# Who tells SyncE that a weight slab is free: a drain of TensorE, or the semaphore of the slab's last matmul

**Trace summary.** How to read it: one execution, slowest core, us unless ns; L and a number is a source line. 1 busy time by engine, 2 the same in 40 slices (tenths; PEclk the granted TensorE clock), 3 DMA queues, 4 the chain that set the end, 5 groups by cost and what they waited for, 6 DMA issues and landing times.

```text
span 2255.3 us, 30110 instructions
## 1 busy us (share of the span) xinstructions
PE 1964.5 (87%) x12745; PEld 1071.2 (47%) x12745; DVE 783.0 (35%) x1742; ACT 433.0 (19%) x1095; POOL 26.8 (1%) x52
## 2 busy tenths in 40 slices
PE   7999999999988989889999876677676799999997
PEld 4444544455444434335768531233332347564755
DVE  2587765344121221241364412100110235333533
ACT  2122711013111111021341111000000222222222
POOL 3000000000000000000000000000000000000000
PEclk9999999999999999999999997889998999999999
DMA  9544325416999999992328489999999833333320
GB/s 292 204 163 156 113 107 203 176 42 253 384 422 423 423 422 422 422 403 89 127 102 294 179 360 422 423 416 416 415 415 419 329 112 113 110 115 112 113 84 19
DMA packets 133827, 575.93 MB, mean 255 GB/s; under 512 B 7448, under 2 KB 16128, under 8 KB 92736
## 3 DMA queue, kind: packets, MB, share of 16 engines
q1 hardware_dynamic: 129312, 556.82, 62.3%
q0 software_dynamic: 3872, 17.00, 2.3%
q10 hardware_dynamic: 512, 0.19, 0.0%
HBM read 572.93 MB, written 1.05 MB: 255 GB/s over the span
## 4 chain that ended last, share of the span: by engine, by line
PE 57%; DMA 18%; issue 8%; PEld 6%; DVE 5%; ACT 2%; PEldq 2%; SPq 0%; DVEq 0%; ACTq 0%
DMA ring<-w_up_e 13%; PE ps L834 10%; PE ps L1194 6%; PE ps L1284 5%; PE ps L1004 4%; PE ps L850 4%; PE ps L1292 3%; PEld ps L1228 3%; PE ps L1426 2%; PE ps L823 2%; DMA ring<-w_xkv 2%; PEldq L763 2%; PE ps L1228 2%; DMA ring<-w_down_e 2%; PE ps L529 1%
## 5 line engine op out<-in xcount | busy, mean ns | idle before, releaser
L1194 PE MATMUL ps<-ring,reg_bc 128*32 128x512 f32 x2896 | 374.8, 654 | 124.9 <-DMA ring<-w_up_e 117.0
L1194 PEld LDWEIGHTS ps<-ring,reg_bc 128*32 128x32 f32 x2896 | 89.7, 115 | 388.2 <-DMA ring<-w_up_e 202.2
L834 PE MATMUL ps<-reg_a,ring 128*128 128x512 f32 (+1 forms) x768 | 255.0, 489 | 3.3 <-issue 3.3
L834 PEld LDWEIGHTS ps<-reg_a,ring 128*128 128x128 f32 x768 | 143.5, 190 | 102.4 <-issue 91.6
L2404 DVE TENSOR_TENSOR xall<-xall,ps 128x512 f32<-128x512 f32 x48 | 32.8, 687 | 444.7 <-PE ps L1160 444.7
L2447 DVE TENSOR_TENSOR reg_a<-ps,reg_e 32x256 f32<-32x256 f32 x192 | 80.7, 420 | 201.1 <-PE ps L1228 198.6
L1284 PE MATMUL ps<-ring,reg_a 128*128 128x512 f32 (+2 forms) x448 | 142.7, 474 | 2.6 <-issue 2.3
L1779 ACT ACTIVATE reg_bc<-ps 128x512 f32<-128x512 f32 x47 | 28.1, 597 | 553.1 <-PE ps L1194 553.1
L1228 PE MATMUL ps<-ring,reg_bc 128*32 128x256 f32 x2048 | 117.5, 381 | 16.1 <-issue 14.7
L823 PE MATMUL ps<-ring,reg_a 128*128 128x512 f32 (+1 forms) x288 | 112.8, 547 | 1.9 <-issue 1.5
L1284 PEld LDWEIGHTS ps<-ring,reg_a 128*128 128x128 f32 x448 | 74.1, 191 | 65.0 <-issue 63.5
(11 more groups left out here) (378 smaller groups left out, 2305.0 us busy)
## 6 DMA issues: line engine op xcount, KB each, us to landing
ring<-w_down_e SPq DMA_DIRECT2D x64, 2048.0 KB, 14.6
ring<-w_gate_e SPq DMA_DIRECT2D x123, 1024.0 KB, 11.2
ring<-w_up_e SPq DMA_DIRECT2D x123, 1024.0 KB, 13.8
ring<-w_in SPq DMA_DIRECT2D x34, 2048.0 KB, 9.3
ring<-w_ada SPq DMA_DIRECT2D x24, 2048.0 KB, 11.2
ring<-w_out SPq DMA_DIRECT2D x8, 2048.0 KB, 8.7
ring<-w_xkv SPq DMA_DIRECT2D x8, 1024.0 KB, 15.1
ring<-w_br_global SPq DMA_DIRECT2D x4, 1024.0 KB, 8.9
```

Source lines behind the costliest of these rows:

```text
L834: mm = pe.matmul(ps[j][:, 0:n], w[:, k, j * P:(j + 1) * P], HT[:, k, 0:n], start=(k == 0), stop=(k == KC - 1))
L1194: mm = pe.matmul(ps[s][32 * j:32 * j + 32, :], XGT[l][:, e // 4, s, 2 * q + k, e % 4 * CAP:(e % 4 + 1) * CAP], w[j // 2][:, k, (j % 2) * C ...
```

**Starting point.**

| | before |
|---|---|
| time, median of 3 runs | 2257.84 us (2257.4 to 2259.53) |
| profiled execution: its time | 2257.13 us |
| profiled execution: span | 2255.3 us |
| mean granted TensorE clock | 0.968 of full speed |
| TensorE matmul (PE) busy | 1964.5 us, 87% |
| TensorE weight load (PEld) busy | 1071.2 us, 47% |
| VectorE busy | 783.0 us, 35% |
| ScalarE busy | 433.0 us, 19% |
| SyncE waits released by the drain's line | 1894.5 us in 242 waits |

**Task.**

```python
for l in range(2):                                  # first block
    mod = silu(c) @ w_ada[l] + b_ada[l]             # (1024 -> 6144), also for c_ctx
    h = modulate(rms_norm(x, norm1_g[l]), sh1, sc1)
    z = h @ w_in[l]                                 # fourier, global and window q k v, 3 gates
    f, og, ow = fourier_mix(z), global_attention(z), window_attention(z)
    g = sigmoid(gate columns of z)
    y = (g0 * (f @ w_br_fourier[l]) + g1 * (og @ w_br_global[l]) + g2 * (ow @ w_br_window[l])) @ w_out[l]
    x = x + g1_ * y
    h = modulate(rms_norm(x, norm2_g[l]), sh2, sc2)
    aff = softmax(h @ w_router[l]); top_aff, top_idx = top_k(aff.T, 32)   # 16 experts
    xg = h[top_idx]
    o = (silu(xg @ w_gate_e[l]) * (xg @ w_up_e[l])) @ w_down_e[l] * top_aff
    x = x + g2 * scatter_add(o, top_idx)
for l in range(2):                                  # second block
    x = x + (moba, differential and stick-breaking attention of rms_norm(x) @ w_in_2[l]) @ w_out_2[l]
    x = x + cross_attention(rms_norm(x) @ w_xq_2[l], mem_n @ w_xkv_2[l]) @ w_xo_2[l]
return rms_norm(x, final_norm_g_2)
```

**Modification.** The last matmul of an expert part that had no semaphore of its own now increments `slab_used` itself. For every other slab SyncE waits for the semaphore that the slab's last group increments anyway, and all drains are gone.

```diff
     slab_used = sem("slab_used")
 
+    def freed_by_itself(p):
+
+        return p[0] == "expert" and p[2] % 6 in (0, 1, 2, 4)
+
     def slab_freed(i):
 
-        if released_by_vector(plan[i]):
-            n = 12 * plan[i][1] + plan[i][2]
-            return at(f"ada_folded@{n // 12}", n + 1 - max(ADA_FOLDED, n // 12 * 12))
-        return slab_used, sum(not released_by_vector(p) for p in plan[:i + 1])
+        kind, l, s = plan[i]
+        if freed_by_itself(plan[i]):
+            return slab_used, sum(freed_by_itself(p) for p in plan[:i + 1])
+        if kind == "ada":
+            n = 12 * l + s
+            if n >= ADA_FOLDED:
+                return at(f"ada_folded@{l}", n + 1 - max(ADA_FOLDED, 12 * l))
+            return at("ada_mm@0", ada_place(0, s) + 1)
+        if kind == "qkv":
+            return at("qkv@1_mm1", 1) if l and s == 0 else at(f"qkv@{l}_mm3", s if l else s + 1)
+        if kind == "gate":
+            return at(f"gate@{l}_mm3", s + 1)
+        if kind == "branch":
+            return at(f"br@{l}", 12 * (s + 1))
+        if kind == "out":
+            return out_ready(l, s, 1, "mm")
+        if kind == "expert":
+            return at(f"{'up_done' if s % 6 == 3 else 'down'}@{l}", (s // 6 + 1) * (2 - l))
+        if kind == "xkv":
+            return at("mem_side", 8 * l + 2 * s + 2)
+        if kind == "xo":
+            return at(f"xo_mm@{l}", 2)
+        name = {"in2": ("G01", "G11", "H2", "G31", "G41", "S3", "V61", "H5"), "out2": ("O01", "O11"), "xq": ("Q1",)}[kind][s]
+        bank, n = BANK_OF[name]
+        return at(f"lin_mm{bank}@{l}", n)
...
-        def last_release(pe):
-            pe.drain().then_inc(slab_used, 1)
...
                 for j in range(4):
                     gate_group(l, b, j, tokens)
                     ada_step(l, (b, j))
                     for m in heads_at(l, b, j):
                         turn_heads(l, m)
-                last_release(pe)
...
                         if q == 3:
                             mm.then_inc(sem(f"up_done@{l}"), 1)
-                    if not early:
-                        last_release(pe)
+                    if not early and q < 3:
+                        mm.then_inc(slab_used, 1)
...
                         if q == 1:
                             mm.then_inc(sem(f"down@{l}"), 1)
-                    last_release(pe)
+                    if q == 0:
+                        mm.then_inc(slab_used, 1)
```

More of the change, by code:

```diff
@@ L732, in ada_step, with ada_product @@
                 ada_sum(product)
-        def ada_product(n, b=6, held=False):
+        def ada_product(n, b=6):
             l, s = divmod(n, 12)
@@ L746, in ada_product @@
             mm.then_inc(sem(f"ada_mm@{l}"), 1)
-            if not held:
-                last_release(pe)
         def ada_turn(n, b=7):
@@ L905, in mixer @@
                 first_part(1, 0, 4)
-                ada_product(1, held=True)
+                ada_product(1)
                 first_part(2, 0, 4)
                 ada_turn(1)
-                ada_product(3, held=True)
+                ada_product(3)
                 first_part(3, 0, 2)
@@ L920, in mixer @@
                     first_part(t, 6, 8)
-                for slab in range(3):
-                    last_release(pe)
             else:
```

**Forecast.** The weight stream was taken to bound the expert stretches, TensorE the mixers and second block. 36 x 0.43 = 15.5 us there plus up to 1 us in the experts, some absorbed by waits, gave 2243 us, range 2236 to 2250.

**Effect.** New time over old: 0.9874, so faster.

| | before | after |
|---|---|---|
| time, median | 2258.69 us (4 runs, 2257.4 to 2260.32) | 2229.84 us (4 runs, 2228.1 to 2231.98) |
| ratio to before | | 0.9874, 95% interval 0.9862 to 0.9886 |
| profiled execution: span | 2255.3 us | 2226.2 us |
| mean granted TensorE clock | 0.968 | 0.962 |
| TensorE matmul (PE) busy | 1964.5 us | 1947.9 us |

The kernel became 28.9 us faster. In a later set of runs, on one chip with the kernel before, the same changed kernel took 2231.49 us against 2256.59 us: ratio 0.9882 (0.9864 to 0.9901), 25.1 us.

The account below looks back on a forecast made before the run.

Parts of the forecast that it names:

- By the program order I keep 36.: Mixers and second block: of 54 drains there, 36 count, the others almost free or ahead of waits; 36 x 0.43 = 15.5 us.
- A drain costs 0.43 us: At a counted drain between two slabs' matmul groups: 0.26 us of gap plus 0.17 us of lost overlap.
- Up to 1 us for the experts, since the DMA queue is full.: Expert stretches, 195 drains: slabs handed back earlier only stand longer in a full queue; start and last drains give up to 1 us.
- Time saved ahead of an expert stage is kept.: Ahead of expert stretches: saved time is kept, since the weight stream restarts when TensorE frees slabs; no separate size.
- SyncE adds nothing.: SyncE's waits for slabs: they name the same group's end and stay in the same order, so 0 us.
- TensorE would be granted a lower clock.: Last 455 us at 0.92 instead of 0.99, as TensorE has no pauses: adds 32 us, about 2275 us; slower given 0.02.

**Why the prediction was wrong.**

The prediction had the mechanism right and summed it too small, in two terms: the number of drains that count outside the experts, and the share of the experts. It put 15.5 us outside the experts and up to 1 us in them, let waits absorb some, and came to 2243 us, 14.8 us below the kernel before as then measured. The gain was 28.9 us, and 25.1 us in a second set of runs; both lie beyond the stated range.

**Main cause.** With a drain behind a slab's last matmul, the next group's first weight load no longer overlaps that matmul, and each such boundary outside the experts took 0.42 us longer in the median, counted from the start of the last matmul ahead of the drain to the start of the first behind it. With drains that signal nothing put back after every slab, and the hand-back left as the change has it, the kernel took 2255.5 us against 2257.5 us for the kernel before and 2231.5 us for the changed one: 24 of the gain's 25 to 29 us were TensorE's own time. Put back only outside the experts they cost 17 us, only in the experts 8 us.

- *"By the program order I keep 36."* This is the first step that failed. The drains were judged by whether a wait for another engine follows in the program. In the traces 47 of the 54 drains cost time, 19.4 us where 15.5 had been counted. Two of the three in a row share the boundary of the third, and the last of all has no matmul behind it. Only four were hidden by a wait: one ahead of attention in each layer of the first block, where the start-to-start distance is the same with and without the drain (1.51 us in layer 0), and one ahead of the second attention unit in each layer of the second block (1.54 and 1.55 us). Those around the branches cost 0.42 us each, those at the end of the output projections 0.27 us. A wait in the program hides a drain whole only if it ends later than the drain does.
- *A drain costs 0.43 us* (a gap of 0.26 us and a lost overlap of 0.17 us). The size was right at the boundary: 0.42 us in the median. By the medians 0.08 us more was lost in the next three matmuls, a term that the prediction did not have. Together 47 boundaries give 19.4 us, and 22.1 us with those matmuls, where the prediction had 15.5.
- *Up to 1 us for the experts, since the DMA queue is full.* This is the second: the term was mis-sized. It was read from a window that began at 760 us. From 570 to 610 us, in layer 0's experts, the stream of the kernel before ran at 377 GB/s and a share of 0.94, against 422 GB/s later. These are windows of the kernel before (us, then busy time of PE, PEld, DVE, ACT and POOL, granted clock, DMA share, GB/s):

```profile
535.00:570.00 35.00, 32.17 (x345) 17.05 (x347) 4.94 (x12) 7.41 (x17) 0.00 (x0) 1.00 0.87 360
570.00:610.00 40.00, 36.32 (x410) 17.38 (x403) 6.95 (x18) 5.42 (x12) 0.00 (x0) 1.00 0.94 377
610.00:700.00 90.00, 80.76 (x868) 36.72 (x870) 18.04 (x42) 11.48 (x27) 0.00 (x0) 1.00 1.01 423
```

  There TensorE still sets the pace, and 15 boundaries cost 5.0 us, of which 3.3 us were left at the end of the stage. With the drains of layer 0's experts 0 to 3 alone put back the kernel was 6 us above the changed one by the ratios; with the other 173 alone, 1.4 us. That drains behind a full queue cost nearly nothing held within the noise; where the queue becomes full was not looked up.
- *Time saved ahead of an expert stage is kept.* Held: between the traces the kernel after is 9.0 us ahead at the start of layer 0's experts and 12.3 us at their end, and it enters and leaves layer 1's experts 19 us ahead.
- *SyncE adds nothing.* Held as far as it was measured: at the boundary from the gates to the branches the issue of the next slab came 0.05 us sooner, measured against ScalarE's read of the same group's bank. The drain's own increment cost 0.04 us per boundary, 1.9 us in all.
- *TensorE would be granted a lower clock.* It did not happen where it would cost. The last 445.6 us ran at 0.99, as before. The mean fell from 0.968 to 0.962 mainly because a stretch of layer 1's experts ran at 0.87 instead of 0.92, where the stream is the bound and the stage kept its length. In the second profiled execution of the changed kernel it was 0.91 there and 0.967 in the mean, so the lower mean does not come with the change.

The sum by the two traces, half-clock stretches aside, is 22.1 us outside the experts and 3.3 us kept in them, 25.4 us; the measured gains were 28.9 and 25.1 us. Of what is left, part is chance. The profiled execution before had 3.4 us at half clock at the start of each layer's attention, and the one after had neither, which is 2.6 us of the 29.1 us between the two spans (windows of the kernel before, same columns):

```profile
230.90:234.30 3.40, 3.40 (x14) 2.07 (x12) 2.41 (x5) 1.44 (x4) 0.00 (x0) 0.50 1.05 386
1128.60:1132.00 3.40, 3.40 (x14) 1.82 (x12) 2.66 (x6) 1.02 (x5) 0.00 (x0) 0.50 0.67 258
```

They do not go with the drains near them: with the 54 drains outside the experts put back, silent, only layer 1's attention had one; with drains only in the experts, so none near attention, it had one too; and with drains in layer 0's first four experts alone, both layers had one. What sets them off was not tried and stays open.

**What to carry to other kernels.**

Hand a buffer back by the semaphore of the last matmul that reads it; a drain of TensorE for that purpose costs the overlap of the next weight load, 0.42 us here in the median, at each boundary where TensorE is the bound. To count such costs, look at the chain of waits or the start-to-start distance at every one of them, not at the program order: here waits hid the drain whole at four of 51 boundaries outside the experts. And before a stage is called bound by its stream, take its start in windows of its own.

**What the runs showed of the hardware that was not expected.**

- A semaphore increment on a drain costs TensorE 0.04 us more than the drain alone (0.42 against 0.38 us from start to start, medians over 47 boundaries in the kernel before and in the changed kernel with drains that signal nothing put back).
- Drains directly behind one another cost less than the first: of three in a row the second and third are recorded with 0.01 us each and end 0.12 and 0.11 us after the one ahead, and the boundary behind them cost 0.64 us in all.
- Stretches of 3.4 us at half clock (0.50 of full speed, so 1.2 GHz) fall at different places in the traces of kernels that differ only in drains, and one cost 1.3 to 1.7 us where TensorE was the bound. The 13 runs of the kernel before in one set lay between 2251.2 and 2264.6 us; differences of one or two microseconds are not read from single executions.
